# Hybrid decoder step: input projection in three rounded passes, mixer by halves of the heads

## The edit

- The projection takes the normed input and the weights each as a rounded part (float32r) and a rounded rest, and multiplies high x high, rest x high and high x rest into one bank.
- `w_in` comes in nine chunks of 256 columns (one of 280), two slots of arena, each rounded by ScalarE and its rest made by GpSimd during the chunk before.
- The input's transpose is rounded by ScalarE, and VectorE makes the rest.
- The four chunks of q and v are followed by the two of u; layer norm runs over 18 halves (four heads each) held for all tiles, and the mixing over the same halves in the last two chunks.
- The keys are kept raw in stage 1; GpSimd splits them in the compress stage between its page loads, where it also splits the values.

```diff
-    wslot = [at(0, [KD, 512]), at(4096, [KD, 512])]
-    kvst = at(8192, [2, 512])
-    h_ring = at(9216, [2, D])
-    sq_big = at(11264, [D])
-    ws_raw = at(12288, [GH, P])
-    vg = at(9216, [2, 512])
-    u_sb = at(10240, [2, 512])
-    oa = at(11264, [2, 512])
-    sq = at(12288, [512])
+    CH = [(1536, 256), (1792, 256), (2048, 280), (1024, 256), (1280, 256), (512, 256), (768, 256), (0, 256), (256, 256)]
+    NC = len(CH)
+    slot_at = [0, 4480]
+    win_raw = [at(slot_at[c % 2], [KD, CH[c][1]]) for c in range(NC)]
+    win_low = [rounded(f"win_low{c}", [P, KD, CH[c][1]], "arena", slot_at[c % 2]) for c in range(NC)]
+    win_high = [rounded(f"win_high{c}", [P, KD, CH[c][1]], "arena", slot_at[c % 2] + KD * CH[c][1]) for c in range(NC)]
+    h_high = rounded("h_high", [P, KD, TOK], "hT")
+    h_low = rounded("h_low", [P, NT, KD, P], "x_all")
+    h_low_s = rounded("h_low_s", [P, KD, NB], "arena", 13760)
+    KV = 3
+    kvst = at(8960, [KV, 280])
+    h_ring = at(9800, [2, D])
+    sq_big = at(11848, [D])
+    sq = at(4096, [256])
+    sq_oa = at(8192, [256]).bitcast(BF16)
+    vn = at(8576, [NT, 512])
...
         def project(c, t):
             n, w, at_n = rows(t), CH[c][1], zn(c, t)
-            pe.wait_ge(w_in_ready[c], 16 if c < 3 else 32)
+            out = pb(at_n % 4)[0:n, 0:w]
+            low = h_low[:, t] if t < NT else h_low_s
+
+            def high_passes(k):
+                pe.matmul(out, h_high[:, k, P * t:P * t + n], win_high[c][:, k, :], start=(k == 0), stop=False)
+                pe.matmul(out, low[:, k, 0:n], win_high[c][:, k, :], start=False, stop=False)
+
+            def low_pass(k):
+                return pe.matmul(out, h_high[:, k, P * t:P * t + n], win_low[c][:, k, :], start=False, stop=(k == KD - 1))
+
             if c == 0:
+                pe.wait_ge(hT_high, t + 1)
                 pe.wait_ge(hT_low, t + 1)
-                pe.wait_ge(hT_high, t + 1)
             if at_n >= 4:
                 pe.wait_ge(z_taken, at_n - 3)
-            for k in range(KD):
-                if at_n == 0:
-                    for k0, _, signal in FIRST:
-                        if k == k0:
-                            pe.wait_ge(w_in_ready[signal], 16)
-                    if k == 4:
-                        turn_h(1)
-                ins = pe.matmul(pb(at_n % 4)[0:n, 0:w], hT[:, k, P * t:P * t + n], wslot[c % 2][:, k, 0:w],
-                                start=(k == 0), stop=(k == KD - 1))
+            if at_n == 0:
+                for piece, (k0, k1) in enumerate(FIRST):
+                    pe.wait_ge(w_in_high, piece + 1)
+                    for k in range(k0, k1):
+                        if k == 4:
+                            turn_h(1)
+                        high_passes(k)
+                for piece, (k0, k1) in enumerate(FIRST):
+                    pe.wait_ge(w_in_low, piece + 1)
+                    for k in range(k0, k1):
+                        ins = low_pass(k)
+            else:
+                pe.wait_ge(w_in_high, c + len(FIRST))
+                pe.wait_ge(w_in_low, c + len(FIRST))
+                for k in range(KD):
+                    high_passes(k)
+                    ins = low_pass(k)
             ins.then_inc(z_ready, 1)
...
+        for c in (1, 2):
+            for t in range(XT):
+                project(c, t)
+                if t >= 1:
+                    turn_k((c - 1) * NT + t - 1)
+        for c in (3, 4, 5, 6):
+            for t in range(XT):
+                project(c, t)
+                if c == 3 and t == 1:
+                    turn_ws()
+        for t in range(XT):
+            project(7, t)
+            if t >= 1:
+                mix(0, t - 1)
+        for t in range(XT + 3):
             if t < XT:
-                project(3, t)
-            if 2 <= t:
-                turn_oa(t - 2)
+                project(8, t)
             if 1 <= t <= NT:
-                mix(t - 1)
-            if t < XT:
-                project(4, t)
+                mix(1, t - 1)
+            if t >= 3:
+                turn_oa(t - 3)
...
+            if t == 5:
+                round_w_in(act, 1)
+        for c in range(1, 5):
             for t in range(XT):
                 take_z(act, c, t)
+                if t == 3:
+                    round_w_in(act, c + 1)
...
+    def round_first(act, piece):
+        k0, k1 = FIRST[piece]
+        act.wait_ge(w_in_first[piece], 16)
+        act.activation(win_high[0][:, k0:k1, :], win_raw[0][:, k0:k1, :], ACT.Copy).then_inc(w_in_high, 1)
+
+    def round_w_in(act, c):
+        act.wait_ge(w_in_ready[c % 2], w_in_loads(c))
+        act.activation(win_high[c][:, :, :], win_raw[c], ACT.Copy).then_inc(w_in_high, 1)
+
+    def low_w_in(pool, c):
+        pool.wait_ge(w_in_high, c + len(FIRST))
+        pool.tensor_tensor(win_low[c][:, :, :], win_raw[c], win_high[c][:, :, :].bitcast(F32), ALU.subtract)\
+            .then_inc(w_in_low, 1)
...
+        for c in (1, 2):
+            for t in range(XT):
+                store_kv(c, t)
+                if t == 4:
+                    low_w_in(pool, c + 1)
+        for c in (4, 5):
+            low_w_in(pool, c)
+        for m in range(2 * XT):
+            n = rows(m % XT)
+            of = slice(NR * (m % 3), NR * (m % 3) + NR)
+            pool.wait_ge(v_var, m + 1)
+            inv_rms(pool, chain.link, lnr[0:n, 1, of], lnr[0:n, 2, of], DH).then_inc(v_inv, 1)
+            if m == 4 or m == XT + 4:
+                low_w_in(pool, 6 + m // XT)
+            if m >= 2 * XT - 2:
+                pool.wait_ge(vn_ready, m + 1)
+                if m == 2 * XT - 2:
+                    dst = O["p_gmlp_v"][0, 0].rearrange("s h d -> s (h d)")
+                else:
+                    dst = O["s_gmlp_v"][0].rearrange("b s h d -> b (s h d)")
+                pool.dma_start(dst, v_rows_of(m % XT)[0:n, :]).then_inc(gv_stored, 16)
+        low_w_in(pool, 8)
...
+    def split_k(pool, chain, part):
+
+        raw = kT_space[0:DH, :].rearrange("p (c n) -> p c n", c=4)
+        if part == 0:
+            pool.wait_ge(kT_ready, 2 * NT)
+            chain.link(pool.tensor_copy(k_low[0:DH, :, :], raw))
+        elif part == 1:
+            chain.link(pool.tensor_copy(k_high[DH:P, :, :], k_low[0:DH, :, :].bitcast(F32)))
+        elif part == 2:
+            chain.link(pool.tensor_tensor(k_low[0:DH, :, :], raw, k_low[0:DH, :, :].bitcast(F32), ALU.subtract))
+        else:
+            pool.tensor_copy(k_high[0:DH, :, :], raw).then_inc(k_split, 1)
...
+        def take_hT_low(t):
             n = rows(t)
-            dve.wait_ge(h_turned, t + 1)
-            dve.tensor_copy(hT[:, 4:8, P * t:P * t + n], pb(5).rearrange("p (k n) -> p k n", k=4)[:, :, 0:n])\
-               .then_inc(hT_high, 1)
+            dve.wait_ge(hT_high, t + 1)
+            if t < NT:
+                dve.wait_ge(h_ready, t + 1)
+            low = h_low[:, t] if t < NT else h_low_s
+            dve.tensor_tensor(low[:, :, 0:n], bank[2].rearrange("p (k n) -> p k n", k=KD)[:, :, 0:n],
+                              h_high[:, :, P * t:P * t + n].bitcast(F32), ALU.subtract).then_inc(hT_low, 1)
 
         def take_kT(m):
             c, t = m // NT, m % NT
             dve.wait_ge(k_turned, m + 1)
-            src = pb(6 + m % 2)[0:DH, 0:256].rearrange("p (g n) -> p g n", g=2)
-            high = k_high[:, 2 * c:2 * c + 2, P * t:P * t + P]
-            link(dve.tensor_copy(high[0:DH], src))
-            dve.tensor_copy(high[DH:P], src)
-            dve.tensor_tensor(k_low[0:DH, 2 * c:2 * c + 2, P * t:P * t + P], src, high[0:DH].bitcast(F32), ALU.subtract)\
-               .then_inc(kT_ready, 1)
+            dve.tensor_copy(kT_space[0:DH, :].rearrange("p (c n) -> p c n", c=4)[:, 2 * c:2 * c + 2, P * t:P * t + P],
+                            pb(6 + m % 2)[0:DH, 0:256].rearrange("p (g n) -> p g n", g=2)).then_inc(kT_ready, 1)
...
+        for m in range(2 * XT + 2):
+            if m < 2 * XT:
+                center(m)
+            if 1 <= m <= 2 * XT:
+                variance(m - 1)
+            if m >= 2:
+                normalize(m - 2)
+        for m in range(2 * XT + 2):
+            if m < 2 * XT:
+                gate_mixed(m)
+            if m >= XT + 2:
+                norm_oa(m - XT - 2)
...
     def stage2_pool(pool, chain):
         for s in range(1, NB):
             load_raw(pool, s, 1, raw_ready_pool)
-        split_v(pool, chain)
+            if s == 1:
+                load_kaug(pool)
+            if 2 <= s <= 5:
+                split_k(pool, chain, s - 2)
+            elif s == 6:
+                split_v(pool, chain)
```

More of the change, by code:

```diff
@@ L249, in build_program @@
     k_turned, kT_ready, v_kept = sem("k_turned"), sem("kT_ready"), sem("v_kept")
-    kv_stored = [sem("kv_stored0"), sem("kv_stored1")]
+    kv_stored = [sem(f"kv_stored{slot}") for slot in range(KV)]
     new_stored, gv_stored = sem("new_stored"), sem("gv_stored")
@@ L312, in zn, with mixer, v_rows_of @@
     def zn(c, t):
```

(175 more changed lines are left out.)

271 lines of the change are left out of this document (97 added, 174 removed).

## The program it belongs to

```python
def mix_prompt(h, lp):                 # h = rmsnorm(x), 1024 prompt rows; 8 sample rows go the same way
    u, v, q, kv_c, kv_s, kv_w, gate = split_proj(h, lp['w_in'], lp['gate_b'])   # z = h @ w_in, 1024 x 2328
    o_a, v_rows = gmlp_mix(u, v, ...)
    k_c, v_c, ... = nsa_context(kv_c, kv_s, lp)         # compress() of keys and values
    ...
def gmlp_mix(u, v, ln_g, ln_b, w_s, b_s):               # 8 heads of 64
    u, vf = gelu(u), gelu(v)
    vn = (vf - mean) * rsqrt(var + EPS) * ln_g + ln_b   # per head
    mixed = einsum('hts,bcshd->bcthd', tril(w_s), vn) + b_s
    return u * mixed, vn[:, last:]
```

## Baseline

| | us |
|---|---|
| time, median of 3 | 1785.94 |
| profiled execution, its own time | 1791.65 |
| its span | 1790.0 |
| TensorE busy | 1676.9 (94%) |
| VectorE busy | 781.9 (44%) |
| ScalarE busy | 473.9 (26%) |
| GpSimd busy | 425.4 (24%) |
| mean granted TensorE clock | 0.963 |

### Its profile

The page is one execution under the profiler, slowest core; times in us unless marked ns, Lnnn a source line. Parts: engine busy times, 40 slices in busy tenths (PEclk is TensorE's granted clock), DMA queues, the critical chain, the costliest instruction groups (busy, mean ns, idle before and its releaser), DMA issues.

```text
span 1790.0 us, 24025 instructions
## 1 busy us (share of the span) xinstructions
PE 1676.9 (94%) x8643; PEld 1302.6 (73%) x8643; DVE 781.9 (44%) x1453; ACT 473.9 (26%) x982; POOL 425.4 (24%) x458
## 2 busy tenths in 40 slices
PE   7999999699778999999899999999999999999996
PEld 3464455388536767767577998999899889988994
DVE  3220243312222789999435235333533443344337
ACT  2200121213111667667424211112111211121112
POOL 1210121212311544445211113111211221122112
PEclk9999999889787899999999999999999999999998
DMA  8220100522722000000400211211121112111202
GB/s 302 72 106 0 47 0 1 132 68 83 205 76 65 7 4 4 4 4 1 176 1 0 72 36 36 70 35 35 35 70 35 35 39 67 35 35 50 56 12 95
DMA packets 93725, 98.87 MB, mean 55 GB/s; under 512 B 6712, under 2 KB 74905, under 8 KB 93561
## 3 DMA queue, kind: packets, MB, share of 16 engines
q1 hardware_dynamic: 70746, 75.43, 13.6%
q0 software_dynamic: 4880, 12.96, 2.4%
q10 hardware_dynamic: 18032, 9.59, 2.0%
HBM read 90.81 MB, written 11.34 MB: 57 GB/s over the span
## 4 chain that ended last, share of the span: by engine, by line
PE 86%; DVE 5%; ACT 2%; DMA 2%; issue 2%; POOL 1%; ACTq 1%; POOLq 0%; DVEq 0%
PE bankpair L354 15%; PE bankpair L2088 9%; PE bankpair L2090 9%; PE bankpair L2089 9%; PE bankpair L2115 5%; PE bankpair L2116 5%; PE bankpair L2117 5%; PE bankpair L856 4%; PE bankpair L1628 3%; PE bankpair L1597 2%; PE bankpair L1708 2%; PE bankpair L1710 2%; PE bankpair L1709 2%; PE bankpair L1599 2%; PE bankpair L1644 2%
## 5 line engine op out<-in xcount | busy, mean ns | idle before, releaser
L2088 PE MATMUL bankpair<-h2T_high,w_high 128*128 128x344 f32 x1056 | 337.6, 320 | 0.0
L2090 PE MATMUL bankpair<-h2T_high,w_low 128*128 128x344 f32 x1056 | 337.1, 319 | 0.0
L2089 PE MATMUL bankpair<-h2T_low,w_high 128*128 128x344 f32 x1056 | 337.1, 319 | 0.0
L354 PE MATMUL bankpair<-work 128*128 128x512 f32 (+3 forms) x720 | 289.9, 559 | 3.1 <-DVE work L614 2.5
L2218 DVE TENSOR_TENSOR x_all<-x_all,bankpair 128x512 f32<-128x512 f32 (+1 forms) x396 | 251.6, 683 | 1.6
L2139 POOL TENSOR_TENSOR w_low<-work,w_high 128x1024 fp32r<-128x1024 f32 x44 | 105.2, 2412 | 566.7 <-ACT w_high L2134 566.6
L354 PEld LDWEIGHTS bankpair<-work 128*128 128x128 f32 (+1 forms) x720 | 127.4, 180 | 148.0 <-issue 139.1
L2204 DVE TENSOR_TENSOR kT_space<-kT_space,bankpair 128x344 f32<-128x344 f32 x66 | 33.9, 513 | 451.4 <-ACT kT_space L2152 451.4
L2088 PEld LDWEIGHTS bankpair<-h2T_high,w_high 128*128 128x128 f32 x1056 | 198.6, 188 | 2.9
L2089 PEld LDWEIGHTS bankpair<-h2T_low,w_high 128*128 128x128 f32 x1056 | 198.1, 188 | 0.8
L2090 PEld LDWEIGHTS bankpair<-h2T_high,w_low 128*128 128x128 f32 x1056 | 198.4, 188 | 0.0
(11 more groups left out here) (297 smaller groups left out, 2361.2 us busy)
## 6 DMA issues: line engine op xcount, KB each, us to landing
work<-in_w_gate SPq DMA_DIRECT2D x22, 512.0 KB, 4.8
work<-in_w_up SPq DMA_DIRECT2D x22, 512.0 KB, 6.1
work<-in_w_down SPq DMA_DIRECT2D x22, 512.0 KB, 3.7
x_all<-in_x_prompt SPq DMA_DIRECT2D x15, 512.0 KB, 12.3
work<-in_w_in SPq DMA_DIRECT2D x3, 2048.0 KB, 8.0
work<-in_cache_kv_cmp SPq DMA_DIRECT2D x32, 128.0 KB, 2.8
work<-in_cache_kv_cmp POOLq DMA_DIRECT2D x32, 128.0 KB, 3.0
work<-in_cache_kv_slc POOLq DMA_DIRECT2D x32, 128.0 KB, 3.6
```

What stands on the lines that cost most here:

```text
L354: ins = pe.matmul(pb(at_n % 4)[0:n, 0:w], hT[:, k, P * t:P * t + n], wslot[c % 2][:, k, 0:w], start=(k == 0), stop=(k == KD - 1))
L2088: pe.matmul(out, wh, high, start=(k == 0), stop=False)
L2089: pe.matmul(out, wh, low, start=False, stop=False)
L2090: ins = pe.matmul(out, wl, high, start=False, stop=(k == KD - 1))
```

## A guess before measuring

TensorE was taken to bound the first stage, mostly through the float32 input projection. The terms -46 - 8 - 12 + 11 gave -55 us from 1785.9, so 1731 us was predicted, range 1712 to 1762.

## Measured

About level: a run takes 0.46% less time than it did.

The changed kernel takes 1781.43 us, the median of 17 runs (1775.15 to 1790.08), against 1790.73 us of the kernel before in 17 runs; the ratio is 0.9954 with a 95% interval of 0.9941 to 0.9967. That is about 8 us less, where 55 were forecast. The profiled execution has a span of 1775.9 us (1777.76 us as timed).

The account below looks back on a forecast made before the run.

Parts of the forecast that it names:

- the projection: First stage, input projection on TensorE: 24 rounded matmuls per tile and chunk take 235 us against 281 in float32, 46 us less.
- The fear that the weight loads set the pace: Projection: weight load before each matmul keeps 0.157 us a step, 305 us, kernel near 1801 us; chance of slower 0.07.
- the mixer and its waits: First stage: splits on ScalarE and GpSimd can come late in the mixer, whose VectorE work nearly fills a step; 4 us more.
- the end of the mixer: Last projection to first compress transpose: norm of the heads finished a chunk earlier leaves about 12 of 24 us; 12 less.
- the load wait: Projection: the 7.66 us for the last weight load at 187.5 us goes, as chunks are loaded a chunk ahead.
- the compress stage: Compress stage: 4096-column key copies on GpSimd between its page loads add 4 us.
- The 3 us more at the start: Kernel start: rounding and a full subtract before tile 0 can multiply add 3 us.

## Afterwards

### Why the prediction was wrong

The direction was right and the size was not: 1731 us forecast, 1781 measured.

**Right: the projection.** It was said that TensorE bounds the first stage and that 256 columns in a rounded pass take 0.120 us, for 46 us less. Measured are 0.117 us a step and 25.3 us for an undisturbed chunk, so about 230 us of projection where the float32 form took 281. The fear that the weight loads set the pace, at 0.157 us, did not come true. It was argued from starts 0.21 us apart in the attention stage; the granted clock there was 0.50, and at that level the 256 columns too start 0.21 us apart.

**The step that failed: the mixer and its waits, put at 4 us.** The matmuls of the projection need 51 us less, but their stage became only 14.3 us shorter, so about 37 us went elsewhere; 30 of them are the waits below, with the slow steps behind them. This is the main cause of the outcome. It was read from the trace that VectorE and GpSimd would be nearly full, but not in which order in-order engines would ask one another. The largest part is the last chunk: 48.8 us, in which TensorE stood five times for 1.73 us at the transpose of an old tile, whose norm VectorE did after the gating of the tile just mixed, and ran at 1.2 GHz behind three of these waits. With these two VectorE steps exchanged and nothing else, the last chunk took 34.4 us and the kernel 1771.2 us, 10 us less. Chunk 1 lost another 10 us: 3.2 us of waiting for the rests of its weights with matmuls at the half clock behind it, then 4.7 us for staging slots, the first of them held by a store that took 12.75 us to land. Chunks 6 and 7 lost about 6 us. A kernel with a fourth slot and earlier rests had no wait for rests any more and gained nothing (ratio 0.9960 against 0.9954): chunk 0 took 4 us more, and chunk 7, where TensorE now waited for the mixer's work on VectorE, 4.6 us more. VectorE's layer norm of half the heads is as long as the projection beside it (2.8 us). The other 7 us of the 37 were not traced.

**Missed: the end of the mixer, put at 12 us less.** From the last projection to the first compress transpose it became 5 us shorter (26.6 to 21.4 us). The forecast counted 24 us from 323.0, where the last mixing matmuls end; the last projection ends at 320.6. ScalarE spends 8.6 us on issuing eight loads of the compress weights just when the last squares are due. The inverse roots, the page requests and the norms stand behind them. Two kernels with these loads moved back got their mixer tiles earlier, but not the first compress transpose: in one the last copy stood behind the loads, in the other the pages were asked for later and TensorE waited 12.3 us for them. What a better order here is worth stays open.

**Missed: the load wait, put at 7.7 us.** The chain of waits before showed 7.66 us of a weight load, but TensorE was projecting other tiles at that time. Its timeline and its waits in the kernel before:

```profile
174.76 19.77 PE L354 MATMUL bankpair<-work 128*128 128x512 f32 x45
195.20 4.99 PE L354 MATMUL bankpair<-work 128*128 128x512 f32 x11 [0.67 <-DMA work<-in_w_in]
```
```profile
PE bankpair L354 <- DMA work<-in_w_in: 0.7, 1, 0.7
```

A piece of the chain is not idle time of the engine that bounds the stage.

**Mis-sized: the compress stage, put at 4 us more.** It grew by 11.0 us. GpSimd's 8.85 us subtract of the keys, between two groups of page requests, blocks VectorE's copies (7.47 us for two that take 0.8) and makes the next pages late, and TensorE waits 5.6 us. With the subtract moved behind the requests the wait for the copies was 8.0 us; with it in eight pieces in its old place the wait for the pages was 7.0 us; with both, TensorE waited for these copies 1.7 us at most (past 350 us), and the kernel took 1776.3 us. With the norm order as well it took 1763.4 us, 18 us under the changed kernel and 1.46% under the kernel before. But these two edits shortened the stage by only 2.5 to 4.1 us. The other 7 to 8 of the 11 us stay open: TensorE ran more of the stage at the 1.2 GHz level (29.6 us, and 30.6 with both edits, against 15.2 before), and no run shows what would end that. The 3 us more at the start were right (2.7).

### What to carry to other kernels

Before pricing a faster TensorE stage by its matmuls, write the order of each in-order engine side by side for one tile of the new schedule and look for a loop: here TensorE's transpose of an old tile waited, through VectorE's order, for the mixing issued just ahead of it, and each 1.7 us pause cost nearly 3 on average with the half clock. A neighbour that had time to spare can become the limit: VectorE was busy for 28% of the float32 projection stage (84.6 of 307 us), and for 26.6 of the 29 us from 197 to 226 us beside the new one. Where two causes end the same wait, removing one alone measures as nothing or worse, so test them together before dropping either.

### What the runs showed of the hardware

VectorE and GpSimd excluded one another for the length of an instruction: two copies of 0.8 us lasted 7.47 us beside an 8.85 us subtract, and 11.27 us beside one of 8.82 us and the GpSimd copy of 3.67 us behind it; an add of 0.42 us lasted 4.67 us beside a subtract of 4.58 us. With the subtract in eight pieces of 1.26 to 1.45 us the copies took 2.23 us, so VectorE does get in between two GpSimd instructions that follow at once; the pieces together took 10.2 us, 1.4 more than the whole.

The 1.2 GHz level did not quite double the step: 0.213 us against 0.117 for 256 columns. TensorE fell to that level after three of five waits of 1.73 us, and not after the other two. The untouched later stages varied by over 12 us from one profiled kernel to the next (1323.7 to 1336.3 us), more than the whole effect of the change; only the 17 runs on each side and the lengths by stage tell it.
